# First products on the high parts alone, the second weight tile behind the first chunk of x, first keys and values made chunk by chunk

### What does this kernel compute?

```python
def even_layer(x, pos, cid, layer_idx, w_in, w_out, ...):
    qa, ka, va, ga, qs, ks, vs, gs = split_cols(x @ w_in, EVEN_SPLITS)
    ...
    s = jnp.einsum('bqhmd,bkhmd->bhmqk', qb, ka).astype(jnp.float32) * (A_DH ** -0.5)
    ...
    p = jax.nn.softmax(jnp.where(visible, s, -jnp.inf), axis=-1)
    w = p[:, :, 0] - lam * p[:, :, 1]
    return jnp.einsum('bhqk,bkhd->bqhd', w.astype(va.dtype), va)
...
for i in range(DEPTH):
    y = even_layer(...) if i % 2 == 0 else odd_layer(...)
    h = layer_norm(ALPHA * h + y, ln_g[i], ln_b[i])
```

### Which lines change?

The first projection steps become `k0` c0, `v0` c0, `k0` c1, `v0` c1, `k0` c2, `v0` c2, `q0` c0. The load of the second weight tile is issued behind the four pieces of the first chunk of x. The first two weight tiles report their high part by a semaphore of its own (`w_hi`), and the products of `k0` and of the first chunk of `v0` are done in passes, high by high first, each of which waits for only the parts that it reads. In the first chunk of `k0` the products by the low part of x come last. The number of matmuls stays the same.

```diff
-X_FIRST = {(k0, c0): n for n, (k0, _, c0, _) in enumerate(X_PIECES)}
+X_OF = [[n for n, p in enumerate(X_PIECES) if p[2:] == chunk] for chunk in CHUNKS]
...
-        return proj("k0", 0) + proj("v0", 0)[:2] + proj("q0", 0)[:1] + proj("v0", 0)[2:]
+        return [("P", kind, 0, c) for c in range(len(CHUNKS)) for kind in ("k0", "v0")] + proj("q0", 0)[:1]
...
             for n, (k0, kn, c0, w) in enumerate(X_PIECES):
                 sp.dma_start(xin[:, k0:k0 + kn, c0:c0 + w], ht[:, k0:k0 + kn, c0:c0 + w])\
                     .then_inc(S[f"x_in_{n}"], 16)
-            weights(1)
+                if n == X_OF[0][-1]:
+                    weights(1)
...
+            def split_first(n):
+
+                raw = wraw[:, n, :].rearrange("p (k c) -> p k c", k=KD)
+                nc.gpsimd.tensor_scalar(wsp[:, n, 0, :, :], raw, 1.0, 1.0, ALU.mult, ALU.mult).then_inc(S["w_hi"], 1)
+                pool.wait_ge(S["w_hi"], n + 1)
+                return nc.gpsimd.tensor_tensor(wsp[:, n, 1, :, :], raw, lo_hi(wsp[:, n, 0, :, :]), ALU.subtract)
...
-                    if (kind, u) == ("y", 0):
+                    if n < 2:
+                        ins = split_first(n)
+                    elif (kind, u) == ("y", 0):
...
-                if s == ("P", "v0", 0, 0):
+                if s == ("W", WEIGHT_AT["q0", 0]):
                     clear_meta_values(0)
...
             def split_x():                                  # ScalarE
                 for n, (k0, kn, c0, w) in enumerate(X_PIECES):
-                    if n == len(X_PIECES) - 2:
+                    if n == X_OF[1][0]:
                         evacuate(PROJ[0])
...
             def split_x():                                  # VectorE
                 for n, (k0, kn, c0, w) in enumerate(X_PIECES):
-                    if n == len(X_PIECES) - 2:
-                        evacuate(PROJ[0])
+                    if n in (X_OF[1][0], X_OF[2][0]):
+                        evacuate(PROJ[n // 2 - 2])
...
-                if c == 0:
+                if c == 0 and s not in PROJ[:2]:
                     pe.wait_ge(S["w_ready"], WEIGHT_AT[kind, u] + 1)
...
+                if (kind, u) == ("k0", 0) or s == ("P", "v0", 0, 0):
+                    first_products(s, dst)
+                    return
                 for k in range(kt):
-                    if turn < len(CHUNKS) and (k, c0) in X_FIRST:
-                        pe.wait_ge(S["x_split"], X_FIRST[k, c0] + 1)
...
+            def first_products(s, dst):
+
+                _, kind, u, c = s
+                c0, w = proj_cols(s)
+                n = WEIGHT_AT[kind, u]
+                whole = list(range(KD))
+                if kind == "v0":
+                    passes = [(0, 0, whole), (0, 1, whole), (1, 0, whole)]
+                elif c == 0:
+                    passes = [(0, 0, whole[0:2]), (0, 0, whole[2:4]), (1, 0, whole[0:4])]
+                    passes += [(a, 0, whole[k:k + 2]) for k in (4, 6) for a in (0, 1)]
+                    passes += [(0, 1, whole[k:k + 2]) for k in (0, 2, 4, 6)]
+                else:
+                    passes = [(a, 0, whole[k:k + 4]) for k in (0, 4) for a in (0, 1)]
+                    passes += [(0, 1, whole[k:k + 4]) for k in (0, 4)]
+                for m, (a, b, ks) in enumerate(passes):
+                    if kind == "k0":
+                        pe.wait_ge(S["x_split" if b else "x_hi"], X_OF[c][ks[-1] // X_PIECES[X_OF[c][0]][1]] + 1)
+                    if c == 0 and a:
+                        pe.wait_ge(S["w_ready"], n + 1)
+                    elif c == 0 and m == 0:
+                        pe.wait_ge(S["w_hi"], n + 1)
+                    for k in ks:
+                        ins = mm(dst, wsp[:, SLOT[kind, u], a, k, :], big[:, b, k, c0:c0 + w],
+                                 start=(m == 0 and k == ks[0]), stop=(m == len(passes) - 1 and k == ks[-1]))
+                ins.then_inc(S["proj_done"], 1)
```

More of the change, by code:

```diff
@@ L902, in trunk_kernel @@
         names = """consts const_pool x_in_0 x_in_1 x_in_2 x_in_3 x_in_4 x_in_5 x_in_6 x_in_7 x_hi x_split
-            w_raw_0 w_raw_1 w_ready y_split wo_hi wo_split_pool wo_split_dve
+            w_raw_0 w_raw_1 w_hi w_ready y_split wo_hi wo_split_pool wo_split_dve
             wo_in_0 wo_in_1 wo_in_2 wo_in_3 wo_in_4 wo_in_5 wo_in_6 wo_in_7 proj_done proj_hi proj_evac proj_read proj_raw rotated q_doubled rms_log rms_inverse q_copied lat_sq lat_add lat_sum lat_root lat_norm lat_split
@@ L1619, in _ @@
                     inverse_root(s[2])
-                elif s[0] == "P" and s != PROJ[0]:
+                elif s[0] == "P" and s not in PROJ[:2]:
                     evacuate(s)
@@ L2037, in _ @@
                     rotate_queries(s[1:])
-                if s[0] == "P" and s != PROJ[0]:
+                if s[0] == "P" and s not in PROJ[:2]:
                     evacuate(s)
@@ L2041, in _ @@
                         constants()
-                    if s == ("P", "v0", 0, 0):
+                    if s == ("P", "v0", 0, 2):
                         negative_lambda()
```

### What did one profiled run look like?

One profiled execution on the slowest core, in us unless ns is written; L12 is line 12 of the kernel. 1 busy time (PEld: TensorE's weight loads), 2 busy tenths in 40 slices (PEclk: granted clock), 3 DMA queues, 4 the chain that ended last, 5 costly groups with the idle time before them and its releaser, 6 DMA issues.

```text
span 1336.0 us, 22119 instructions
## 1 busy us (share of the span) xinstructions
PE 1286.5 (96%) x8228; PEld 1212.8 (91%) x8228; DVE 860.3 (64%) x1943; ACT 582.5 (44%) x1376; POOL 466.5 (35%) x429
## 2 busy tenths in 40 slices
PE   8999999999999999998999999998999999999997
PEld 8999998999899999997788999998998998998886
DVE  5785858586687848669555323654767676776455
ACT  3444546364745526256101012534666475665200
POOL 4323231323225142246533324563323233234531
PEclk9999999999999999998999999999999999999999
DMA  6100010101010011213233311122111121114342
GB/s 228 33 32 32 33 49 16 49 33 48 33 40 30 32 45 52 66 33 131 72 123 126 112 32 63 64 84 83 33 44 44 53 72 33 40 52 145 116 158 79
DMA packets 46346, 88.25 MB, mean 66 GB/s; under 512 B 3984, under 2 KB 28560, under 8 KB 46112
## 3 DMA queue, kind: packets, MB, share of 16 engines
q1 hardware_dynamic: 43792, 78.45, 17.9%
q10 hardware_dynamic: 2448, 8.39, 1.6%
HBM read 66.84 MB, written 19.98 MB: 65 GB/s over the span
## 4 chain that ended last, share of the span: by engine, by line
PE 75%; DVE 11%; ACT 7%; issue 3%; POOL 2%; DMA 1%; SPq 0%; ACTq 0%; DVEq 0%; POOLq 0%
PE bank L2138 37%; PE bank L2296 14%; PE bank L2209 9%; PE bank L2268 7%; PE bank L2231 6%; DVE ring L1906 2%; ACT rtmp L1442 2%; PE bank L2125 1%; DVE pb L1888 1%; ACT pb L1546 1%; DVE stat L1840 1%; DMA wraw<-in_w 1%; PE bank L2252 1%; ACT ring L1562 1%; ACT ring L1558 1%
## 5 line engine op out<-in xcount | busy, mean ns | idle before, releaser
L2138 PE MATMUL bank<-big,wsp 128*128 128x344 f32 (+2 forms) x2880 | 522.7, 327 | 8.8 <-DVE big L1692 2.8
L2138 PEld LDWEIGHTS bank<-big,wsp 128*128 128x128 f32 x2880 | 457.0, 189 | 15.6 <-POOL wsp L1115 4.7
L1114 POOL TENSOR_SCALAR wsp<-wraw 128x1024 fp32r<-128x1024 f32 (+4 forms) x88 | 85.2, 968 | 540.4 <-PE bank L2138 421.0
L1906 DVE TENSOR_TENSOR ring<-bank,ring 128x512 fp32r<-128x512 f32 (+3 forms) x280 | 154.9, 570 | 70.7 <-ACT ring L1558 43.5
L2296 PE MATMUL bank<-big,wsp 128*128 128x512 f32 x800 | 192.0, 398 | 1.8 <-DVE big L1945 1.2
L2296 PEld LDWEIGHTS bank<-big,wsp 128*128 128x128 f32 x800 | 149.4, 189 | 37.1 <-DVE big L1945 1.7
L1115 POOL TENSOR_TENSOR wsp<-wraw,wsp 128x1024 fp32r<-128x1024 f32 (+4 forms) x88 | 178.7, 2030 | 7.3
L2138 PE MATMUL bank<-h1t,wsp 128*128 128x344 f32 (+2 forms) x1080 | 173.2, 321 | 1.5 <-DVE lraw L1753 1.5
L2138 PEld LDWEIGHTS bank<-h1t,wsp 128*128 128x128 f32 x1080 | 169.6, 188 | 3.7 <-DVE lraw L1753 1.8
L1558 ACT ACTIVATE ring<-bank 128x512 fp32r<-128x512 f32 (+1 forms) x200 | 105.8, 555 | 107.8 <-PE bank L2231 75.8
L2231 PE MATMUL bank<-eye,pb 128*128 128x128 f32 x892 | 132.7, 275 | 10.4 <-POOL pb L1311 3.5
(11 more groups left out here) (157 smaller groups left out, 1561.0 us busy)
## 6 DMA issues: line engine op xcount, KB each, us to landing
wraw<-in_w SPq DMA_DIRECT2D x47, 512.0 KB, 3.4
wraw<-y_scratch SPq DMA_DIRECT2D x17, 448.0 KB, 3.8
woraw<-in_wo SPq DMA_DIRECT2D x12, 512.0 KB, 5.5
y_scratch<-ot SPq DMA_DIRECT2D x37, 128.0 KB, 1.7
xres<-in_x SPq DMA_DIRECT2D x8, 512.0 KB, 4.6
h_scratch<-res ACTq DMA_DIRECT2D x8, 512.0 KB, 2.6
gate_scratch<-gtmp SPq DMA_DIRECT2D x8, 512.0 KB, 2.9
gate<-gate_scratch SPq DMA_DIRECT2D x8, 512.0 KB, 3.7
```

Source lines behind the costliest of these rows:

```text
L1114: pool.wait_ge(S["pool_step"], tick(nc.gpsimd.tensor_scalar(hi, raw, 1.0, 1.0, ALU.mult, ALU.mult)))
L1906: V.tensor_tensor(to, bank[T_BANK[t]][from_, 0:w], lo_hi(R[from_, r % NRING, 0, 0:w]), ALU.subtract)\
L2138: ins = mm(dst, wsp[:, SLOT[kind, u], a, k, :], rhs[:, b, k0 + k, c0:c0 + w], start=(k == 0 and a == 0 and b == 0), stop=last)
```

### How fast was the old version?

| | |
|---|---|
| median of 3 runs | 1339.86 us (1338.02 to 1341.89) |
| profiled execution | 1337.81 us, span 1336.0 us |
| TensorE matmul | 1286.5 us busy, 96% of the span, 8228 matmuls |
| VectorE | 860.3 us, 64% |
| ScalarE | 582.5 us, 44% |
| GpSimd | 466.5 us, 35% |
| chain that ended last | TensorE 75%, VectorE 11%, ScalarE 7%, issue 3%, GpSimd 2%, DMA 1% |

### What was predicted before the run?

TensorE was taken to bound the kernel; the seven chunks were to end 3 to 4 us earlier, and 3.5 us of that was taken to last, giving 1336.4 us, range 1331.5 to 1340.5.

### Did it help?

The edit hardly moved the run time (+0.13%).

The changed kernel takes 1342.63 us, the median of 20 runs (1341.34 to 1344.97); the kernel before takes 1341.1 us beside it (20 runs, 1338.02 to 1342.61). The ratio is 1.0013, with a 95% interval of 1.0007 to 1.0019: slower by 1.5 us. The two profiled executions (1337.81 us before, 1344.41 us after) lie on either side of their medians: TensorE's clock drops at a few places behind the start, near 225, 940 and 1125 us, in some executions and not in others, and each such drop costs 1.3 to 1.7 us. One execution of the first experiment was disturbed as a whole (7128.94 us) and is left out; with it, that kernel's median would be 1339.07 and not 1338.67 us.

A forecast was written before the change was run, and what follows sets the result against it.

The forecast's parts named there:

- the next query chunks can fill its place: Behind the first queries: later query chunks replace the third values, so most of the start's gain lasts, taken as 3.5 us.
- The start was sized for the full clock: First seven chunks: TensorE starts some 2.5 us earlier and ends them at 34.3 to 35.3 us, 3 to 4 us earlier.
- The way to the other side that the forecast named: Waits of attention: new order leaves fewer projections as fill, some 5 us new idle time eat the gain, about 1342 us.

The follow-up runs named there:

- the first experiment: Changed kernel with the third chunk of values put back behind the first queries and the third keys moved up; 1338.67 us, ratio 0.9982 to the kernel before.

### Why was the prediction wrong?

The forecast was 1336.4 us, 3.5 us faster; measured were 1342.63 us, 1.5 us slower than the kernel before.

**The main cause: the third chunk of values was the work that covered the path of the first queries.** From the last product of the first query chunk, three engines need 3.9 us to hand it on (ScalarE 0.93, VectorE 1.06, GpSimd 1.63 us and the steps between). Before, TensorE did 24 matmuls of the values in that time and the scores followed almost at once, at 38.51 us. The change does all values first, and TensorE then idles 3.91 us. With the third values put back behind the queries (the third keys then move up by one place) and everything else of the change kept, the wait is gone and the kernel takes 1338.67 and 1338.12 us in two series, 4.0 and 4.5 us below the changed kernel and 0.18% and 0.22% below the kernel before; the intervals of the ratios lie clear of the changed kernel's. With the third values moved ahead of the first queries in the kernel before, and nothing else of the change, the kernel takes 1347.01 us, 6.3 us more than before, with a wait of 3.82 us in the same place.

**The step that failed: "the next query chunks can fill its place".** The forecast took it that the third values are no longer needed behind the first queries, since later query chunks would run there; it priced the wait at nothing, and 3.91 us were measured. TensorE takes its steps in the order of a list made beforehand. The list has the first scores straight behind the steps that the change reorders, because the scheduler starts its clock there and takes the first queries as ready; the later query chunks come behind the scores, and the change left that part of the list as it was. (The two lists of TensorE differ in their first seven steps only; that a new order of the first chunks gives another list, as the description of the kernel has it, doesn't hold for this change.) So the forecast used the idle TensorE in a way in which no one had told it to be used. Even listed by hand, the second query chunk gave back only part: 1339.68 us, with two new waits of 0.91 and 1.73 us behind the first scores, where its own path crossed VectorE's reading of those scores and a weight split on GpSimd, and with a lower clock behind them.

**The start was sized for the full clock.** The first chunk of keys was to be done at about 11.5 us, the seven chunks at 34.3 to 35.3 us, and the first queries at about the same 34.7 us as before. In the profiled execution the first chunk ended at 13.9 us and the seven, with the first queries as the last, at about 36.9 us: TensorE had started early, but waited 1.63 us for the second piece of x, and from about 9.7 to 13 us ran at half the granted clock, 8 matmuls in 1.70 us, just as before the change. In an execution of the kernel with the third values put back the clock stayed at 1.00 there, 13 matmuls in 1.70 us; the first chunk ended at 12.05 us and the seven chunks at 35.0 us, inside the forecast. The kernel with the second queries listed first has the changed order of the seven chunks, and in its execution the clock stayed at 1.00 there too: the first queries were done at 35.19 us, and the first scores still began only at 39.07 us, against 38.51 us before. So the sum held at the full clock, the clock was not to be counted on, and the first scores gain nothing at either clock.

**What was right.** What is won or lost at the start mostly lasts: the shift between the two traces is 4.82 us at 139 us and 5.15 us at 1111 us. A clock drop can still take some of it: the kernel with the third values put back is 3.1 us ahead of the kernel before at 136 us, and 1.4 us ahead at 890 us, behind a drop near 220 us. The rest of the change is worth 2.1 to 2.5 us by the medians of that kernel, of the 3.5 us of the forecast. Adding the wait of 3.9 us gives 1.4 to 1.8 us slower, and 1.5 us was measured. That may be luck: the sum leaves out the slow clock behind the wait, and the kernel in which only the values were moved lost 6.3 us with nearly the same wait. The way to the other side that the forecast named, new idle time that eats the gain and 1342 us, had the right size and nearly the right kind. Its reason was another: no fill was missing later on; one piece of fill had been moved from behind a wait to ahead of it.

**The rivals.** That the early weight load or the early start makes the loss is out: with both kept and the third values put back, the kernel is 2.1 to 2.5 us faster than before. That the late first scores, and not the idle TensorE, cost through the attention behind them is not ruled out by the times. In most of the runs both come together, and the one run that parts them, with the second queries listed first, is 3 us below the changed kernel by the medians but overlaps it by the ratios (1.0001, 0.9992 to 1.0010, against 1.0013, 1.0007 to 1.0019). Its trace speaks against the late scores: they begin 0.56 us behind those of the kernel before, and yet it is 0.82 us ahead at a weight split that both have (138.30 against 139.12 us). Useful work done by TensorE, and not the time of the first scores, goes with the outcome there.

**What stays open.** The slow clock behind the wait took 2.5 us of the profiled execution. 24 filler matmuls in the wait removed it in a trace, but brought the median from 1342.63 to 1341.89 us only, and in that trace later clock drops ate the 2.9 us. So the share of the clock in the loss is not shown. Nor is it settled why moving the values alone costs 6.3 us by the medians and 5.3 us at the start of its trace; the interval of the ratio (1.0030 to 1.0058) holds both.

### What carries over to other kernels?

Before work is moved forward on a busy in-order engine, look at what it stood behind: if it followed the producer of a path through other engines, it was covering that path, and its new place must leave something of the same length behind. Read from the engine's own list what will stand in the gap, since free work further down the list fills nothing. A second way to fill the gap is judged by the path that it needs itself, on every engine that it passes.

### What did the runs show of the hardware?

The same early matmuls ran at either level of TensorE's clock in different executions. With the change, the granted clock was 0.50 (1.2 GHz) from about 9.7 to 13 us in one profiled execution, after TensorE had waited 1.63 us for x; with filler added much later it fell too (0.55 on the mean of 8.8 to 11.2 us), after a wait of 1.74 us. In two more executions with this start it stayed at 1.00 (2.4 GHz), after waits of 1.11 us (third values put back) and 0.85 us (second queries listed first). Four executions don't show that the length of the wait decides it. After the wait of 3.91 us the clock was 0.50 for some 6 us, though TensorE was busy again from 40.79 us on; with the wait filled by matmuls it was 1.00 in the same stretch. Such drops also come later in the run, near 225, 940 and 1125 us, in some executions only, at 1.3 to 1.7 us each, so that a single trace of each kernel gave a difference of 6.6 us in the span where the medians differ by 1.5 us. The Trainium skill says of this, in TensorE: Matmul & The Clock Gate, Part 1: The HAM clock gate, that the clock has two levels and follows how busy TensorE has been of late; the levels of 0.50 and 1.00 in these traces agree.
